# Attention scores and weighted values, issued for one head or for two heads in turn

**Trace summary.** How to read it: one execution, slowest core, us unless ns; L and a number is a source line. 1 busy time by engine, 2 the same in 40 slices (tenths; PEclk the granted TensorE clock), 3 DMA queues, 4 the chain that set the end, 5 groups by cost and what they waited for, 6 DMA issues and landing times.

```text
span 1985.0 us, 35099 instructions
## 1 busy us (share of the span) xinstructions
PE 1953.0 (98%) x14489; PEld 1928.4 (97%) x14489; DVE 1495.6 (75%) x2150; ACT 962.9 (49%) x1507; POOL 58.6 (3%) x80
## 2 busy tenths in 40 slices
PE   6999999999999999999999999999999999999998
PEld 6999999999999999999999999999988999999998
DVE  7869669678889688588797884895476796875974
ACT  7536335337756345245554452453265663552542
POOL 0000000002200000000000000000010000000000
PEclk9999999999999999999999999999999999999999
DMA  3322222322222223223212322233200122232221
GB/s 140 110 80 107 86 86 86 107 75 80 81 88 85 83 88 110 92 87 107 75 69 86 107 86 86 89 115 107 84 22 1 65 102 90 87 107 69 102 96 59
DMA packets 55152, 172.70 MB, mean 87 GB/s; under 512 B 6320, under 2 KB 12752, under 8 KB 54976
## 3 DMA queue, kind: packets, MB, share of 16 engines
q1 hardware_dynamic: 52624, 165.50, 24.2%
q0 software_dynamic: 784, 3.04, 0.4%
q10 hardware_dynamic: 1584, 1.90, 0.3%
HBM read 167.72 MB, written 3.69 MB: 86 GB/s over the span
## 4 chain that ended last, share of the span: by engine, by line
PE 89%; DVE 6%; ACT 2%; issue 2%; ACTq 0%; POOL 0%; POOLq 0%; DVEq 0%
PE ps L591 45%; PE ps L564 39%; DVE gw L1430 1%; PE ps L825 1%; PE ps L850 1%; PE ps L932 1%; PE ps L835 1%; DVE raw L1460 1%; DVE rstd L1681 1%; DVE gw_f L1764 0%; PE ps L690 0%; DVE w_lo L1430 0%; DVE raw L1467 0%; ACT xs_hi L1150 0%; ACT w_hi L986 0%
## 5 line engine op out<-in xcount | busy, mean ns | idle before, releaser
L591 PE MATMUL ps<-xs_hi,gw 128*128 128x288 f32 x4928 | 995.5, 296 | 19.0 <-DVE gw L1430 15.8
L591 PEld LDWEIGHTS ps<-xs_hi,gw 128*128 128x128 f32 x4928 | 794.9, 188 | 22.4 <-DVE gw L1430 17.1
L591 PE MATMUL ps<-xs_lo,gw 128*128 128x288 f32 x2464 | 727.8, 295 | 0.0
L591 PEld LDWEIGHTS ps<-xs_lo,gw 128*128 128x128 f32 x2464 | 463.4, 188 | 0.3
L1430 DVE TENSOR_TENSOR gw<-raw,gw 128x1024 fp32r<-128x1024 f32 (+1 forms) x352 | 382.3, 1089 | 51.5 <-ACT gw L1008 31.6
L564 PE MATMUL ps<-act_hi,w_hi 128*128 128x288 f32 x1648 | 352.8, 296 | 0.9 <-DVE w_lo L1430 0.7
L564 PE MATMUL ps<-act_lo,w_hi 128*128 128x288 f32 x1648 | 352.7, 296 | 0.0
L564 PE MATMUL ps<-act_hi,w_lo 128*128 128x288 f32 x1648 | 352.6, 296 | 0.0
L986 ACT ACTIVATE w_hi<-raw 128x1024 fp32r<-128x1024 f32 (+1 forms) x140 | 141.2, 1009 | 379.5 <-PE ps L564 375.8
L564 PEld LDWEIGHTS ps<-act_hi,w_hi 128*128 128x128 f32 x1648 | 265.4, 189 | 1.3 <-issue 1.3
L564 PEld LDWEIGHTS ps<-act_lo,w_hi 128*128 128x128 f32 x1648 | 265.5, 189 | 0.0
(11 more groups left out here) (210 smaller groups left out, 1987.0 us busy)
## 6 DMA issues: line engine op xcount, KB each, us to landing
raw<-w_gu SPq DMA_DIRECT2D x176, 512.0 KB, 4.1
raw<-w_dn SPq DMA_DIRECT2D x32, 512.0 KB, 3.6
raw<-w_dn SPq DMA_DIRECT2D x32, 384.0 KB, 3.2
raw<-w_dn SPq DMA_DIRECT2D x32, 320.0 KB, 3.0
raw<-w_rec SPq DMA_DIRECT2D x20, 512.0 KB, 3.3
raw<-w_dn SPq DMA_DIRECT2D x32, 192.0 KB, 3.1
raw<-w_out SPq DMA_DIRECT2D x8, 512.0 KB, 3.3
raw<-w_q SPq DMA_DIRECT2D x8, 512.0 KB, 3.3
```

Source lines behind the costliest of these rows:

```text
L591: ins = nc.tensor.matmul(ps[:, bank, 0:HT], gv(wt, w)[:, 0, p * P:(p + 1) * P], xb(xt, p, b)[:, 0, :], start=start and i == n == 0, stop=s ...
```

**Old kernel.**

| | before |
|---|---|
| time, median of 3 runs | 1984.51 us (1984.27 to 1985.84) |
| span of the profiled execution | 1985.0 us |
| PE, PEld busy | 1953.0 us (98%), 1928.4 us (97%) |
| DVE, ACT, POOL busy | 1495.6 us (75%), 962.9 us (49%), 58.6 us (3%) |
| chain that ended last: PE, DVE, ACT | 89%, 6%, 2% |
| lines L825, L850 and L835 in that chain | 1% each |

**Computes.**

```python
s = jnp.einsum('bnqkgd,bnskd->bnkgqs', qg, k).astype(jnp.float32) * (HEAD_DIM ** -0.5)
...
s = jnp.where(valid[:, None, None], s + bias, NEG)
...
m = jnp.maximum(jnp.max(s, axis=-1, keepdims=True), sink)
p = jnp.exp(s - m)
p = p / (jnp.sum(p, axis=-1, keepdims=True) + jnp.exp(sink - m))
o = jnp.einsum('bnkgqs,bnskd->bnqkgd', p.astype(v.dtype), v)
```

**Modification.** TensorE's list in attention is reordered. Heads 0 and 1 are scored as before. From head 2 on, scores are issued by pairs, block by block, in turn for the even head (partitions 0 to 63) and the odd head (64 to 127). Values are issued by pairs too, in turn for the output's two partition halves, after the weights of both heads were copied. The lists of VectorE, ScalarE and GpSimd are unchanged.

```diff
+                def pair_scores(m):
+                    g = m // 4
+                    pe.wait_ge(dve_evac, evac(base["q"] + m))
+                    pe.wait_ge(exp_made, 2 * m)
+                    for b in range(NBLK):
+                        lo, hi = max(b - 1, 0) * P, (b + 1) * P
+                        c = (b % 2) * 256 + (0 if b else P)
+                        for i in range(2):
+                            r = slice(64 * i, 64 * i + 64)
+                            ins = nc.tensor.matmul(ps[:, 4 - 4 * i + b // 2, c:c + hi - lo],
+                                                   q_p[r, m, b * P:(b + 1) * P], kdup[r, g, lo:hi],
+                                                   start=True, stop=True)
+                            if b == NBLK - 1:
+                                ins.then_inc(scores_done, 1)
...
-                def values(h):
-                    m, p, g = h // 2, 64 * (h % 2), h // 8
-                    pe.wait_ge(pt_ready, h + 1)
-                    if h == 0:
+                def values(m):
+                    g = m // 4
+                    pe.wait_ge(pt_ready, 2 * m + 2)
+                    if m == 0:
                         pe.wait_ge(dve_evac, evac(base["q"] + KD - 1))
-                    if h % 2 == 0 and m >= 2:
+                    if m >= 2:
                         pe.wait_ge(att_ready, m - 1)
                     for b in range(NBLK):
                         for t in ([0] if b == 0 else [2 * b - 1, 2 * b]):
                             kb = b if t == 2 * b else b - 1
-                            ins = nc.tensor.matmul(ps[p:p + 64, 2 + m % 2, b * P:(b + 1) * P],
-                                                   v_tok[:, kb, 64 * g:64 * g + 64],
-                                                   pt[h % 2][:, t * P:(t + 1) * P],
-                                                   start=t in (0, 2 * b - 1), stop=t == 2 * b)
-                    ins.then_inc(pv_done, 1)
+                            for i in range(2):
+                                ins = nc.tensor.matmul(ps[64 * i:64 * i + 64, 2 + m % 2, b * P:(b + 1) * P],
+                                                       v_tok[:, kb, 64 * g:64 * g + 64],
+                                                       pt[i][:, t * P:(t + 1) * P],
+                                                       start=t in (0, 2 * b - 1), stop=t == 2 * b)
+                                if t == 2 * (NBLK - 1):
+                                    ins.then_inc(pv_done, 1)
...
-                for h in range(N_HEADS + 1):
-                    if h + 2 < N_HEADS:
-                        scores(h + 2)
-                    if 0 < h < N_HEADS:
-                        turn(h)
-                    if h == N_HEADS - 1:
+                for m in range(N_HEADS // 2):
+                    if m > 0:
+                        turn(2 * m)
+                    if 2 * m + 2 < N_HEADS:
+                        pair_scores(m + 1)
+                    turn(2 * m + 1)
+                    if 2 * m + 2 == N_HEADS:
                         sample_scores(0)
-                    if h >= 1:
-                        values(h - 1)
+                    values(m)
```

**Outcome.** Slower: a run takes 1.2% more time than it did.

| | before | after |
|---|---|---|
| time, median | 1984.45 us (4 runs) | 2009.12 us (2008.5 to 2009.72, 4 runs) |
| span of the profiled execution | 1985.0 us | 2006.7 us |
| PE busy | 1953.0 us | 1942.5 us |
| DVE busy | 1495.6 us | 1494.6 us |

The ratio of after to before is 1.0123 (95% interval 1.0109 to 1.0138): 24.7 us slower. TensorE is busy for less time than before and waits for more.

The account below looks back on a forecast made before the run. The prediction took TensorE to bound the kernel before in the attention stretch. It added 10 us for the series and 5.5 us for the low clock to 1984.5 us: 2000 us, range 1992 to 2013.

Parts of the forecast that it names:

- The series: Attention, per pair: VectorE's work 7.5 us, turn 0.9, scores 1.9 follow one another; 10.3 us against 8.6, about 10 us.
- The clock: TensorE idles over 3 us per cycle; clock 0.50 in about half of it, turn and scores double: 5 to 6 us.
- VectorE's shadow: Values wait for a copy behind the pair's second turn, but hidden behind VectorE's work; no time was added for it.
- The way to the other side: VectorE's share of the series stays hidden; a pair takes 7.6 us against 8.6, seven times: 1977 us; faster given 0.05.

**Why the prediction was right in direction and short in size.**

The change was forecast slower, 2000 us, within 1992 to 2013; it took 2009.12 us against 1984.45, slower by 24.7 us where 15.5 was forecast. **The main cause** is the order in which TensorE now issues its work: the scores of the next pair of heads stand behind a turn that needs the last normalising of the current pair, so VectorE's work, a turn and scores follow one another instead of overlapping, and the idle TensorE that results falls to the lower of its two clocks. With that clock held up the new order cost about 9 to 10 us; the low clock made it 24.7.

**The series: right.** The forecast was 10.3 us a pair against 8.6, some 10 us in all. With the clock held at 1.00 by transposes that compute nothing, the changed kernel took 10.08 us a pair and 1994.23 us in all, 8.7 us above the kernel before in the same set of runs. With the scores paired and the values put back to one head at a time, a pair took 10.08 us too, with no filling, in an execution of 1995.33 us (median 1996.8; two of the four runs had a lower clock). VectorE's 7.3 us a pair, the turn's 0.98 and the scores' 1.77 are the whole of it.

**The clock: right in kind, mis-sized.** The forecast gave it 5.5 us; it cost 14.9 us, the difference between 2009.12 us and the 1994.23 us with the gaps filled. In the attention the granted clock averaged 0.70, and TensorE's gaps before the odd heads' turns were up to 3.5 us long. The forecast let turn and scores double in half of each cycle and put that at 5 to 6 us without spelling it out; half of a doubled 2.8 us (0.9 and 1.9) would be 8.4 us in six cycles. In the trace of the changed kernel the scores and the turn on the chain grew by 0.64 us a pair against the full-clock series, some 4 us in six pairs. The step that failed was to let only these two grow. Values were said to stay in VectorE's shadow; at half the clock (1.2 instead of 2.4 GHz) the paired values take 3.0 to 3.2 us instead of 1.68, and the turn before them up to 1.76 instead of 0.98, and so they come out of it. Over five pairs VectorE was done 1.68 us (mean) before the next turn could start, while the chain ran through ScalarE's copy and the values; that is some 10 us in six pairs, and the forecast had nothing for it. The two together make up the 14.9. That the range, up to 2013 us, held the measured time owes something to luck, for its middle left this term out.

**Moving the values away does not help by itself.** With values one pair later the kernel still took 2009.84 us: for most pairs they were off the chain, but the clock was now low during the scores, which took up to 3.36 us. Filled gaps brought this version to 1996.34 us. So it is the clock, not the place of the values, that makes up the larger part of the loss.

**The halves do run side by side.** Sixteen score passes of two heads took 1.79 us, as eight of one head did before, and 28 values passes took 1.68 us at full clock, as 14 of one head did before (1.67 from their start to the next group's); issuing the heads one after the other in the same order made the kernel 9.5 us slower. The Trainium skill, "TensorEngine Tiling (Array Packing)", Key Properties, says that different tiles of the array can load weights and multiply in parallel; the trace agrees, with the two heads' values starting 0.01 us apart. The same page, PSUM Bottleneck, says that tiling speeds up TensorE but not the work of bringing results out of PSUM; the trace agrees, since TensorE's busy time fell by 10.5 us, even with part of its work at the low clock, and VectorE's, which reads the scores from PSUM, stayed at 1495 us.

**The way to the other side existed, in another order.** The forecast's rival was a pair that costs only VectorE's 7.6 us, 1977 us in all. Pairing the values alone, with scores still two heads ahead of the turn, and placing the values before the next pair's first turn gave 7.83 us a pair, set not by VectorE but by the round of scores, values, turn and ScalarE's copy, rounding and exponentials; with the gap at the start filled it took 1980.78 us, 0.998 of the kernel before (0.9971 to 0.9989), and without that 1983.72 us, which is not clear of the kernel before. Filling the gap at the start of the kernel before itself was not tried; it might be worth up to 1.6 us, an estimate from the one scores, turn and values group that ran at the low clock there. With the same values behind that turn instead of before it the kernel took 1991.76 us: ScalarE's copy waited for the values, and its rounding and VectorE's next work waited behind the copy. That made about 8.3 us a pair at full clock and 9.97 where the clock fell.

**What to carry to other kernels.**

Before taking work off the busiest engine, list what its instructions shield: reordering them to form pairs can turn two engines that overlap into two that take turns. Where the shortened engine is TensorE, the saved time becomes gaps, and a gap can halve the clock of what comes after; an estimate must then be made at both clocks for everything that TensorE does near the chain, the hidden parts too. Here it paid, by 0.2% and with the clock held up at the start, to pair only the products whose operands were ready anyway, and to leave alone those that keep another engine supplied.

**What the runs showed of the hardware.**

Work without use can be worth its time. In all 229 transposes of the identity, put where TensorE would have waited, kept the granted clock at 1.00 and took 14.9 us off the changed kernel; 24 of them at the start of the attention took 2.9 us off the kernel with paired values, single scores and the values before the next turn.

Whether the clock falls does not follow from the length of a gap alone. In the profiled execution with scores paired and values single, TensorE waited 1.1 to 1.9 us before each turn from 1460 us on, and the clock stayed at 1.00 (in two of the four runs of that kernel, though, its mean was lower, 0.992 against 0.997); in the kernel before, a gap of 1.25 us, after other short ones, was followed by 0.50 for some 3 us. And a gap of 1.26 us before head 5's turn, in the same place of two kernels that up to there issue the same work, was followed by 0.50 in the one profiled execution and by 1.00 in the other. The runs do not say what sets these apart.
